# Other places for a mixer's small tiles, and weights of the second FFN loaded in an earlier stage

### What is the reference?

```
x = x + 0.5 * swiglu(rmsnorm(x, norm_ffn1), w1_gate, w1_up, w1_down)
h = rmsnorm(x, norm_mix)
c, v, o, g, q, k, vn = split(h @ w_in)
y_ml = mlstm_mixer(c, v, o, g + b_gates, ...)      # two directions, chunkwise, then rmsnorm and a sigmoid gate
y_na = na_mixer(q, k, vn, gq_na, gk_na, rpb)       # 8 x 16 window attention with a position bias
x = x + concat([y_ml, y_na]) @ w_out
x = x + 0.5 * swiglu(rmsnorm(x, norm_ffn2), w2_gate, w2_up, w2_down)
x = rmsnorm(x, norm_final)

def swiglu(x, w_gate, w_up, w_down):
    return (silu(x @ w_gate) * (x @ w_up)) @ w_down
```

### What does the change do?

Four small tiles of the mLSTM mixer (`ml_h`, `ml_squares`, `y_ml`, `y_mlT`) get other places, so that the fourth `raw` buffer (191 to 207 KB) has no tile of the attention loop in it. Two `down` buffers and one `f_w_hi` buffer change places: the downs then lie where the attention bias lay. SyncE issues the load of chunk 3 and of w_down chunks 1 and 2 at the end of its mixer part, after waits on `bias_ready` and on the last `n_max`; chunk 4 now takes `raw` buffer 0 and waits for the split of chunk 0, ahead of the wait for the mixers' outputs. In FFN2 each load of w_down now stands ahead of the gate and up load it used to follow.

```
@@ mix
-    hs = mem.at("ml_h", 191.5, [P, MLH, MLD])
-    h_squares = mem.at("ml_squares", 193.5, [P, MLH, MLD])
-    y_ml = mem.at("y_ml", 199.5, [P, MLH, MLD])
-    y_ml_t = mem.at("y_mlT", 201.5, [P, MLH, P])
+    hs = mem.at("ml_h", 207, [P, MLH, MLD])
+    h_squares = mem.at("ml_squares", 209, [P, MLH, MLD])
+    y_ml = mem.at("y_ml", 23, [P, MLH, MLD])
+    y_ml_t = mem.at("y_mlT", 209, [P, MLH, P])
@@ mix, sync
         for c in range(1, 3):
             prefetch.load(sp, c)
+        sp.wait_ge(bias_ready, PAIRS)
+        prefetch.load(sp, 3)
+        sp.wait_ge(n_max, 2 * STEPS)
+        for c in range(1, 3):
+            prefetch.load_down(sp, c)
@@ Prefetch
-    SLOT = (0, 1, 2, 0, 3, 1, 2, 0, 3, 1, 2)
+    SLOT = tuple(c % 4 for c in range(COUNT))
...
-        self.down = [mem.at(f"f_down{i}", at, [P, 2, D]) for i, at in enumerate((211, 87, 95))]
-        self.w_hi = [mem.at(f"f_w_hi{i}", at, [P, KD, BANK], F32R) for i, at in enumerate((103, 39))]
+        self.down = [mem.at(f"f_down{i}", at, [P, 2, D]) for i, at in enumerate((211, 39, 47))]
+        self.w_hi = [mem.at(f"f_w_hi{i}", at, [P, KD, BANK], F32R) for i, at in enumerate((103, 87))]
@@ finish, sync
+        load_weights(sp, 4)
         for name in mixed_in.y_ready:
             sp.wait_ge(*name)
         sp.dma_start(g_all[:], final_gain.rearrange("o d -> (o d)").partition_broadcast(P)).then_inc(final_loaded, 16)
-        load_weights(sp, 3)
-        sp.wait_ge(mixed, HALVES)
-        weights.load_down(sp, 1)
-        weights.load(sp, 4)
-        weights.load_down(sp, 2)
         for c in range(5, COUNT):
+            load_down(sp, c - 2)
             load_weights(sp, c)
-            load_down(sp, c - 2)
```

### What did one profiled run look like?

How to read it: one execution, slowest core, us unless ns; L and a number is a source line. 1 busy time by engine, 2 the same in 40 slices (tenths; PEclk the granted TensorE clock), 3 DMA queues, 4 the chain that set the end, 5 groups by cost and what they waited for, 6 DMA issues and landing times. The chain is left out here.

```text
span 1020.9 us, 11985 instructions; the slowest of 8 cores (1013.7 to 1020.9 us)
## 1 busy us (share of the span) xinstructions
PE 975.8 (96%) x4461; PEld 797.2 (78%) x4461; DVE 704.9 (69%) x901; ACT 439.7 (43%) x652; POOL 374.9 (37%) x203
## 2 busy tenths in 40 slices
PE   5999999999999999999999999999999999897886
PEld 5888888888888888877788888887777887566664
DVE  5895886767766766666778767742887657567675
ACT  6751543243243243243333334641337224485562
POOL 0227666645645645315454134100100140034453
PEclk9999999999999999999999999999999999999998
DMA  8204243422423422399973335003335685289970
GB/s 246 84 1 134 83 155 93 134 83 93 136 81 93 145 72 93 104 309 304 313 187 96 93 93 154 1 1 103 88 83 167 109 202 186 92 235 298 298 259 21
DMA packets 99931, 141.03 MB, mean 138 GB/s; under 512 B 20801, under 2 KB 69122, under 8 KB 98466
## 3 DMA queue, kind: packets, MB, share of 16 engines
q1 hardware_dynamic: 90658, 122.80, 40.6%
q10 hardware_dynamic: 9024, 17.30, 5.6%
q0 software_dynamic: 192, 0.16, 0.1%
HBM read 119.44 MB, written 20.81 MB: 137 GB/s over the span
## 5 line engine op out<-in xcount | busy, mean ns | idle before, releaser
L93 PE MATMUL bank<-b_hi,a_w_hi 128*128 128x512 f32 x560 | 217.9, 389 | 0.0
L94 PE MATMUL bank<-b_lo,a_w_hi 128*128 128x512 f32 x560 | 217.9, 389 | 0.0
L95 PE MATMUL bank<-b_hi,a_w_lo 128*128 128x512 f32 x560 | 217.9, 389 | 0.0
L93 PE MATMUL bank<-down_hi,act_hi 128*128 128x512 f32 x308 | 120.2, 390 | 2.9 <-DVE down_lo L828 2.5
L95 PEld LDWEIGHTS bank<-b_hi,a_w_lo 128*128 128x128 f32 x560 | 105.1, 188 | 21.9
L94 PEld LDWEIGHTS bank<-b_lo,a_w_hi 128*128 128x128 f32 x560 | 105.1, 188 | 21.8
L93 PEld LDWEIGHTS bank<-b_hi,a_w_hi 128*128 128x128 f32 x560 | 105.1, 188 | 21.7
L95 PE MATMUL bank<-down_hi,act_lo 128*128 128x512 f32 x308 | 120.0, 389 | 0.0
L94 PE MATMUL bank<-down_lo,act_hi 128*128 128x512 f32 x308 | 119.9, 389 | 0.0
L803 POOL TENSOR_TENSOR down_sum<-down,down 128x1024 f32<-128x1024 f32 (+1 forms) x30 | 74.4, 2483 | 106.6 <-DVE down_lo L828 96.2
L351 POOL TENSOR_TENSOR a_w_sum<-raw_up 128x512 f32<-128x512 f32 x50 | 72.6, 1465 | 106.5 <-PE bank L95 47.2
(11 more groups left out here) (295 smaller groups left out, 1844.2 us busy)
## 6 DMA issues: line engine op xcount, KB each, us to landing
raw_act<-act_scratch ACTq DMA_DIRECT2D x30, 512.0 KB, 6.4
act_scratch<-act_sums SPq DMA_DIRECT2D x11, 1280.0 KB, 4.5
proj_raw<-w_in SPq DMA_DIRECT2D x48, 256.0 KB, 5.9
raw_up<-w_up SPq DMA_DIRECT2D x11, 1024.0 KB, 7.6
f_down<-w_down SPq DMA_DIRECT2D x11, 1024.0 KB, 14.9
f_raw<-w_gate SPq DMA_DIRECT2D x11, 1024.0 KB, 13.4
f_raw<-w_up SPq DMA_DIRECT2D x11, 1024.0 KB, 16.4
raw_gate<-w_gate SPq DMA_DIRECT2D x10, 1024.0 KB, 6.8
```

What stands on the lines that cost most here:

```text
L93: pe.matmul(out, w_hi, r_hi, start=first, stop=False)
L94: pe.matmul(out, w_hi, r_lo, start=False, stop=False)
L95: return pe.matmul(out, w_lo, r_hi, start=False, stop=last)
```

### How fast was the old version?

| what | value |
|---|---|
| time, median of 3 runs | 1022.59 us |
| profiled execution: its time, and the span of its slowest core | 1022.72 us, 1020.9 us |
| spans of the 8 cores in it | 1013.7 to 1020.9 us |
| TensorE busy, share of the span | 96% |
| granted TensorE clock of the cores | 0.992 to 0.998 |
| share of the chain that ended last: DMA of w_down, and next GpSimd's `f_d_lo` | 6%, 2% |
| first pass of FFN2, end of the last one | 900.6 us, 1014.7 us |
| issue of the loads of chunks 1 and 2 | 858.0 to 867.2 us |
| issue of the load of chunk 3, and of the first w_down in FFN2 | 895.2 us, 898.5 us |

### What happened to the run time?

Change in run time: -0.92%.

The changed kernel takes 1013.45 us (median of 4 executions) beside 1022.68 us, 9.2 us less. In some executions the cores of one die run at a lower granted clock for part of the time and end later, as one of each four did here (1097.15 and 1043.87 us): without it the medians are 1012.68 and 1022.59 us, 9.9 us less, and every ratio in this document leaves such executions out. The ratio is 0.9908, with a 95% interval of 0.9886 to 0.9931. The profiled execution took 1012.42 us, and the spans of its cores run from 1005.2 to 1010.6 us (before: 1013.7 to 1020.9 us). The slowest core is core 3 in the profile after and core 6 in the profile before.

The account below looks back on a forecast made before the run. The prediction took FFN2 to be bound by loads, then by TensorE: 900.6 us plus 11 chunks of 8.7 to 9.0 us plus some 5 us puts the last pass near 1002 instead of 1014.7 us; forecast 1010 us, range 1005 to 1016.5.

Parts of the forecast that it names:

- the loads of FFN2 came too late: FFN2: bound by loads at about 300 GB/s; moving 4.2 MB into the idle gap ends later loads 10 to 14 us sooner.
- The attention loop doesn't pay: Attention loop before FFN2: the moved tiles add no work and the loop's order stays the same; no loss counted.
- The way to the other side: Loads slow the attention loop, FFN2 starts later, VectorE keeps chunks at nearly 11 us: about 1026 us; slower by over 0.2%: 0.03.
- The pace is TensorE's: FFN2 after the change: each chunk is loaded before its split needs it, so TensorE sets 8.7 to 9.0 us a chunk.
- The forecast's FFN2: FFN2 from 900.6 us, 11 chunks of 8.7 to 9.0 us and some 5 us of latency: last pass near 1002 us.
- the 5 us of latency: FFN2's start and end: some 5 us in all, added to the 11 chunks.

### Why was the prediction right, and where it was off?

The forecast was 1010 us, in a range of 1005 to 1016.5 us; measured were 1013.45 us, 9.2 us less than before where 12.6 us were forecast. "Stretch" is the time from the start of TensorE's first pass over the weights' low part in FFN2 to the start of its last pass.

**The main cause, as forecast: the loads of FFN2 came too late, and the change puts 4.2 MB of them, and chunk 4, into time in which the DMA engines did little or nothing.** From 880 to 890 us they moved 1 GB/s before and 304 GB/s after. The FFN2 stretch fell from 110.7 to 101.2 us on core 3, which was compared in both kernels, with the same start (902.9 and 902.8 us). Over the eight cores its median fell from 110.0 to 101.2 us. In the kernel before, halving the gate and up loads of chunks 5 to 10 and changing nothing else brought it to 102.9 us; with the change's early loads issued late again it was 106.2 us. ScalarE's waits for w_down, 30.4 us on core 3, were gone after the change.

**The attention loop doesn't pay, as forecast.** On the core that was compared, FFN2 starts within 0.1 us of the same time, although the DMA engines are 86% busy where they were idle; over the eight cores it starts at 897.4 to 902.8 us, before at 899.9 to 903.5 us. The way to the other side that the prediction named, a slower loop, didn't happen.

**"The pace is TensorE's": this step failed.** The prediction took it that, with the loads in time, TensorE would set the pace, at 8.7 to 9.0 us a chunk. TensorE's own pace is 8.41 us, and the changed kernel runs at 9.2 us. What sets the pace is VectorE, whose split of the gate and up weights takes 2.28 us alone and 5.4 to 6.4 us when GpSimd's split of w_down lies over it. With GpSimd's split cut to 16 of 1024 columns in the changed kernel, all VectorE splits took 2.3 us, the pace became 8.41 us, and the stretch 94.2 us, 7.0 us less. The same cut in the kernel before was worth 2 to 4 us, all of it after the last load. The prediction saw VectorE at 7.2 to 8.0 us of work in 10, but let it set the pace only in its rival, beside a slower attention loop. That busy time already had waiting for GpSimd in it (one split of 4.67 us in most chunks), and it grows when the chunks come closer together: per chunk, the two splits took 4.67 + 2.28 = 6.95 us before, and (2.27 + 2.28 + 5.77 + 6.38) / 2 = 8.35 us after.

**The size: the start was off, and the length was right by luck.** The forecast's FFN2, 900.6 to 1002 us, is 101.4 us long, and the measured stretch is 101.2 us. But the forecast meant an FFN2 at TensorE's pace, and that one measures 94.2 us: the chunks at 8.7 to 9.0 us and the 5 us of latency were some 7 us too much, and the clash of the two splits, 7.0 us, was missing. The two errors cancel. The miss of 3.4 us comes from the start and from taking one core for all. In the profiled execution the last pass ended at 1004.4 us instead of 1002, on a core that began FFN2 at 902.8 us where the core of the forecast had begun at 901.0 us; the other 1.0 us is the median over the profiled execution's 1012.42 us. The forecast rests on the slowest core of the profile before, and that core had the longest stretch of the eight (113.3 us; the median was 110.0) and an early start. Its stretch fell by 12.1 us, close to the forecast; the core that is slowest in the profile after had 110.7 us before, and 9.5 us to gain. Which core is the slowest changes from execution to execution: it was core 3, 0 and 7 in three executions of the changed kernel.

**The order of the queue was left out of the sum.** Putting each w_down load ahead of the gate and up load is worth about 4 us where the loads are issued late (stretch 106.2 us, 110.0 us before; that kernel also has the change's places and ring, which were not taken apart). Beside the early loads it is worth 0.8 us: with the old order restored and the early loads kept, the stretch was 102.0 us. So leaving it out cost the forecast little.

### What carries over to other kernels?

A stage bound by its loads gains from issuing them in an idle stretch ahead of it, up to the point where the next engine binds: look for that engine before adding up the bytes (here 7.0 us of the gain stayed behind it). Its busy share under the old bound is no measure of room when its instructions stretch beside another engine's, so compare the shortest and the longest duration of one form (2.28 and 6.3 us here). On several cores, take the loss core by core: the slowest core's loss (12.1 us here) is not what the slowest core after the change will gain (9.5 us). And a sum that meets the measured time can hold two errors that cancel; what each stage takes alone has to be measured for that to be seen.

### What did the runs show of the hardware that wasn't expected?

An elementwise operation of VectorE with two SBUF operands and one of GpSimd don't run side by side in these traces: the later one ended about its own time after the earlier one (2.15 us after, where it takes 2.28 us alone; 4.48 us after, where it takes 4.64 us). VectorE's 2.28 us became up to 6.38 us in the record, and GpSimd's 4.64 us became 6.41 us. With GpSimd's operation cut short, all 24 splits on VectorE took 2.3 us or less. VectorE's small operation with one operand in PSUM took 0.41 us inside GpSimd's operation as outside.

With loads no longer late, the FFN2 stretch of the eight cores agreed within 0.1 us (101.2 to 101.3 us), where it had spread over 6.1 us (107.2 to 113.3 us) while the loads set the pace. The granted clock of TensorE was 1.00 on all eight cores from 900 to 1000 us; before, it fell to 0.83 to 0.85 in one to three windows of ten us on six of the eight.
